# First loads queued in order of use, write-backs later, and the first V product contraction-outer, in a hybrid encoder block on eight cores

## The chip, the cores and the metric

The kernel runs on all 8 cores of one Trainium2 chip. Every core computes an eighth of the tokens and needs nothing from the others. The metric is the device time in microseconds (us) of the slowest core, as the median of several runs. A profiled execution has a trace of its own; the rows below are from that trace, on the slowest core (core 0).

## The reference

The input has 4 sequences of 8192 tokens and 1024 channels. One layer computes:

```python
h = rmsnorm(x, norm1_g)
p = einsum('bsd,de->bse', h, w_in)            # 2560 columns: B, C, x~ | u, v, 512 each
y_a = B * causal_depthwise_conv(C * x~, conv_w)        # width 3
v = layernorm(v, gmlp_ln_g, gmlp_ln_b)
y_b = u * spatial_gating(v, gmlp_ws, gmlp_bs)          # 128x128 position mixing per head
y = concat(rmsnorm(y_a), rmsnorm(y_b))
x = x + y @ w_out
h2 = rmsnorm(x, norm2_g)
x = x + relu(h2 @ w_up)**2 @ w_down           # 1024 -> 4096 -> 1024
out = rmsnorm(x, final_g)
```

All inputs are float32; the kernel multiplies in bfloat16.

## The kernel before

Each core has 4096 tokens in eight tiles of 512 (`NMT`), handled in four groups (`NGRP`) of two tiles, mA and mB. The tokens are stored transposed, channels on the partitions: a tile X is 128 partitions x 8 chunks k x 512 tokens in float32, 2 MB, in one of three buffers (tile m in buffer m modulo 3). `load_x` brings it in four pieces of 512 KB.

The weights come in 12 pieces through a ring of four SBUF buffers (`RING`, 2 MB of bfloat16 each, piece i in slot i modulo 4): 0 is V (half a piece), 1 holds B and C, 2 holds x~ (called X) and U, 3 is w_out, and then UP0, DN0, ... UP3, DN3. In group 0 a weight is read in float32 from its input and cast to bfloat16 by a DMA issued from POOL (`cast_piece_to_ring`, L386, and for pieces 1 and 2 in quarters of 256 columns, `cast_quarter`, L372). It is then written back in bfloat16 to a scratch in HBM by a DMA issued from SP (`save_piece`, L380). From group 1 on, SP loads it from there (`load_piece`, L396). A slot may only be filled again when the matmuls that read it and the write-back are done.

A tile passes these stages. `stage0`: squares on ACT (L425), adds on DVE (L427), a sum over the partitions on PE, Ln and Exp on ACT (L415, L417) and eight multiplications on DVE, which write HT chunk by chunk (L445). `stage1_v`: four accumulations of eight matmuls, one per 128 tokens and per bank of PSUM, then sums and squares for the layer norm on ACT (L500, L503) and VH (L523). `stage1_conv`: for each of four channel chunks c the products C, X and B, eight matmuls each; Z, YA on DVE and ACT; POOL copies the last two columns of Z for the next tile (L560). `halo_stage` computes the two columns of Z ahead of the core's first token, with 64 small matmuls on 32 columns. `stage1_su`: for each c the S product (position mixing, needs VH) and the U product. Then `y_norm`, `out_proj`, `norm2`, and four times `ffn_up` and `ffn_down` for both tiles, and `final`. "The front" in the text below is the work of group 0 up to the last S product of mB.

What runs in which order on an engine isn't written by hand. `Sched.add` notes each operation with what it reads and writes, an estimated duration and a priority; `Sched.schedule` is a list scheduler, which gives each operation a bottom level (the longest chain of estimated durations behind it), then takes for each engine, among what is ready at that time in its model, the one with the lowest `prio` number and then the highest bottom level. Each engine then executes its list strictly in order, POOL and SP with their DMA issues too, and waits at each operation for the semaphores that it needs. So a change of an estimated duration can move any operation of the program.

All of it is emitted by `pe_group` for PE (one line for all matmuls, L356). At the start, before: the cast of V; three quarters that wait for V (a token `tokv`); three more that wait for those (`toks`); two more and w_out that wait for those (`toks1`). SP issues the small tables, tile 0 and whatever else is ready; tile 1 waits for the first three quarters.

## Time and profile before

| | us |
|---|---|
| median of 3 runs (1418.55 to 1419.46) | 1418.76 |
| span of the profiled execution, slowest core (0) | 1418.0 |
| spans of the eight cores | 1406.8 to 1418.0 |
| PE busy in that span | 1336.8 (94%) |
| DVE, ACT, POOL busy | 561.8, 610.7, 24.3 |
| DMA bytes moved (bfloat16 side of casts) | 156.26 MB |

A row of the table of windows gives, for a stretch of the span, the busy time of each engine with the number of instructions, then the granted clock of TensorE (1.00 is 2.4 GHz, 0.50 is 1.2 GHz), the mean busy share of the 16 DMA engines, and the GB/s that they moved, counted on the side that is written. The share can pass 1, since packets of two queues overlap. PEld, the weight loads, runs beside PE. In a timeline row the first number is the start in us, the second the time to the end; brackets at the end hold the engine's idle time before it and what ended it.

### The profile page before, as it was taken

What the parts mean: (1) busy time and instruction counts of PE and PEld (TensorE: products, weight loads), DVE (VectorE), ACT (ScalarE), POOL (GpSimd) and SP (SyncE); (2) the same over time, 40 slices, a digit from 0 to 9 for tenths busy, and PEclk for the clock granted to TensorE, in tenths of its full rate; (3) what the DMA queues carried; (4) which work ended last, traced back from release to release, by engine and by line L of the source; (5) the groups of instructions that cost most, each with busy time, mean ns of one, the idle gap of its engine ahead of it and who ended that gap; (6) DMA issues with size and microseconds to landing.
All of it is one profiled execution on the core that took longest, in us unless ns stands there. A gap on an engine that the chain in (4) does not pass through costs nothing.

```text
span 1418.0 us, 18208 instructions; the slowest of 8 cores (1406.8 to 1418.0 us)
## 1 busy us (share of the span) xinstructions
PE 1336.8 (94%) x6384; PEld 602.9 (43%) x6384; DVE 561.8 (40%) x915; ACT 610.7 (43%) x1093; POOL 24.3 (2%) x54
## 2 busy tenths in 40 slices
PE   1689999999999899999999999999999989999996
PEld 0234444444444344444444444444444434444442
DVE  3156631302475743112257562131147564311215
ACT  2434553153564471432555354415356436143252
POOL 1100000000000000000000000000000000000000
PEclk9899999999999999999999999999999999999998
DMA  9999975652173212210336311121117221131003
GB/s 219 156 215 188 209 159 134 171 135 74 60 259 115 103 60 68 110 60 30 120 117 239 119 60 60 60 86 63 60 60 238 102 77 60 61 118 60 0 1 119
DMA packets 39241, 156.26 MB, mean 110 GB/s; under 512 B 2288, under 2 KB 15728, under 8 KB 33520
## 3 DMA queue, kind: packets, MB, share of 16 engines
q1 hardware_dynamic: 20432, 130.98, 26.1%
q0 software_dynamic: 18720, 24.12, 11.5%
q8 instruction: 53, 0.87, 0.3%
q14 instruction: 36, 0.29, 0.1%
HBM read 138.31 MB, written 40.89 MB: 126 GB/s over the span
## 4 chain that ended last, share of the span: by engine, by line
PE 90%; DMA 4%; DVE 4%; issue 2%; ACT 0%; POOL 0%; DVEq 0%; ACTq 0%; POOLq 0%
PE PS L356 90%; DMA RING<-w_in 4%; DVE ATY L445 1%; DVE HT L445 1%; DVE X L445 1%; DVE SQ L427 0%; DVE T L580 0%; ACT SQ L425 0%; POOL RING L372 0%; ACT RS L415 0%; DVE X L645 0%; ACT RS L417 0%; DVEq L253 0%; DVEq L297 0%; DVE X L608 0%
## 5 line engine op out<-in xcount | busy, mean ns | idle before, releaser
L356 PE MATMUL PS<-HT,RING 128*128 128x512 bf16 x3072 | 682.6, 380 | 12.7 <-DMA RING<-w_in 11.4
L356 PE MATMUL PS<-ATY,RING 128*128 128x512 bf16 x2560 | 573.3, 382 | 16.4 <-DVE ATY L445 15.9
L356 PEld LDWEIGHTS PS<-HT,RING 128*128 128x128 bf16 x3072 | 300.2, 98 | 375.0 <-issue 16.7
L645 DVE TENSOR_TENSOR X<-PS,X 128x512 f32<-128x512 f32 x256 | 176.8, 691 | 553.3 <-PE PS L356 553.2
L356 PEld LDWEIGHTS PS<-ATY,RING 128*128 128x128 bf16 x2560 | 251.5, 98 | 323.5 <-issue 27.6
L629 ACT ACTIVATE RL<-PS 128x512 f32<-128x512 f32 x256 | 151.9, 597 | 430.5 <-PE PS L356 429.9
L425 ACT ACTIVATE SQ<-X 128x512 bf16<-128x512 f32 x192 | 115.9, 625 | 147.9 <-DVE X L645 47.2
L632 ACT ACTIVATE ATY<-RL 128x512 bf16<-128x512 f32 x256 | 158.9, 630 | 19.8
L445 DVE SCALAR_TENSOR_TENSOR HT<-X,PRM,RS 128x512 bf16<-128x512 f32 x128 | 86.2, 746 | 72.4 <-ACT RS L417 72.1
L356 PE MATMUL PS<-RING,HT 128*128 128x512 bf16 x256 | 62.3, 398 | 15.4 <-DVE HT L445 15.4
L427 DVE TENSOR_TENSOR SQ<-SQ 128x512 bf16<-128x512 bf16 x96 | 40.6, 423 | 72.3 <-ACT SQ L425 72.3
L608 DVE TENSOR_TENSOR X<-PS,X 128x512 f32<-128x512 f32 x64 | 42.7, 687 | 29.6 <-PE PS L356 29.5
L356 PE MATMUL PS<-SQ,ONESD 128*128 128x512 bf16 x96 | 37.1, 390 | 14.9 <-DVE SQ L427 14.9
L356 PEld LDWEIGHTS PS<-RING,HT 128*128 128x128 bf16 x256 | 25.7, 102 | 48.1 <-issue 21.2
L445 DVE SCALAR_TENSOR_TENSOR X<-X,PRM,RS 128x512 f32<-128x512 f32 x64 | 43.1, 746 | 6.5 <-ACT RS L417 6.2
L500 ACT ACTIVATE RL<-PS 128x512 f32<-128x512 f32 x32 | 19.0, 595 | 59.1 <-PE PS L356 59.1
L434 ACT ACTIVATE SQ<-YB 128x512 bf16<-128x512 f32 x32 | 19.0, 624 | 41.7 <-PE PS L356 34.5
L415 ACT ACTIVATE RS<-PS,EPST 128x512 f32<-128x512 f32 x40 | 27.3, 683 | 22.0 <-PE PS L356 21.9
L541 ACT ACTIVATE CT<-PS 128x512 f32<-128x512 f32 x32 | 18.9, 592 | 36.7 <-PE PS L356 20.0
L543 DVE TENSOR_TENSOR Z<-PS,CT 128x512 f32<-128x512 f32 x32 | 21.8, 689 | 28.5 <-PE PS L356 20.0
L549 DVE SCALAR_TENSOR_TENSOR YA<-Z,PRM,YA 128x512 f32<-128x512 f32 x32 | 23.6, 747 | 15.0 <-ACT YA L546 15.0
L546 ACT ACTIVATE YA<-Z,PRM 128x512 f32<-128x512 f32 x32 | 22.7, 718 | 9.7 <-DVE Z L543 9.3
(56 smaller groups left out, 337.3 us busy)
## 6 DMA issues: line engine op xcount, KB each, us to landing
RING<-sc_up SPq DMA_DIRECT2D x12, 2048.0 KB, 7.8
RING<-sc_dn SPq DMA_DIRECT2D x12, 2048.0 KB, 7.9
X<-xT SPq DMA_DIRECT2D x32, 512.0 KB, 12.5
oT<-X SPq DMA_DIRECT2D x32, 512.0 KB, 4.4
RING<-w_up POOLq DMA_DIRECT2D x4, 2048.0 KB, 18.7
sc_up<-RING SPq DMA_DIRECT2D x4, 2048.0 KB, 6.9
RING<-w_down POOLq DMA_DIRECT2D x4, 2048.0 KB, 16.4
sc_dn<-RING SPq DMA_DIRECT2D x4, 2048.0 KB, 9.5
```

The source lines that it names most:

```text
L356: ins = e.matmul(o, lhsT=l, rhs=r, start=st, stop=sp)
L415: S.add("act", lambda e: e.activation(out=out_ap, in_=in_ap, func=AF.Ln, bias=EPST[:, :], scale=1.0), reads=reads + [("const",)], writes=[ ...
L425: S.add("act", lambda e, c=c: e.activation(out=SQ[:, c, :], in_=src[:, c, :], func=AF.Square), reads=[src_keys[c]], writes=[("SQ", c)], pr ...
L427: S.add("dve", lambda e, j=j: e.tensor_tensor(out=SQ[:, 2 * j, :], in0=SQ[:, 2 * j, :], in1=SQ[:, 2 * j + 1, :], op=ALU.add), reads=[("SQ" ...
L445: S.add(eng, lambda e, k=k: e.scalar_tensor_tensor(out=out_fn(k), in0=src_fn(k), scalar=pcol(gbase, k), in1=RS[slot][:, :], op0=ALU.mult, ...
L543: S.add("dve", lambda e, c=c, ci=ci, bX=bX: e.tensor_tensor(out=Z[:, c, 2:2 + MT], in0=PS[bX][:, :], in1=CT[ci][:, :], op=ALU.mult), reads ...
L546: S.add("act", lambda e, c=c: e.activation(out=YA[:, c, :], in_=Z[:, c, 2:2 + MT], func=AF.Identity, scale=pcol(CW, 3 * c + 2)), reads=[(" ...
L549: S.add("dve", lambda e, c=c: e.scalar_tensor_tensor(out=YA[:, c, :], in0=Z[:, c, 1:1 + MT], scalar=pcol(CW, 3 * c + 1), in1=YA[:, c, :], ...
L608: S.add("dve", lambda e, dc=dc, bank=bank: e.tensor_tensor(out=X[xb][:, dc, :], in0=PS[bank][:, :], in1=X[xb][:, dc, :], op=ALU.add), read ...
L629: S.add("act", lambda e, ri=ri, bank=bank: e.activation(out=RL[ri][:, :], in_=PS[bank][:, :], func=AF.Relu), reads=[("ps", bank)], writes= ...
L632: S.add("act", lambda e, ri=ri, fc=fc: e.activation(out=AT[:, fc, hm * MT:(hm + 1) * MT], in_=RL[ri][:, :], func=AF.Square), reads=[("RL", ...
L645: S.add("dve", lambda e, dc=dc, bank=bank: e.tensor_tensor(out=X[xb][:, dc, :], in0=PS[bank][:, :], in1=X[xb][:, dc, :], op=ALU.add), read ...
```

## The change

- At the start SP issues, in a fixed order (`seq`): prm, the four pieces of tile 0, the halo's input XH, the two halves of wst, bsf. Then tile 1, which waits for the second cast quarter. Tile 2's load waits for the last HT chunk of tile 0's `norm2`.
- POOL casts, in a fixed order, V in two halves over the contraction (which wait for the second piece of tile 0), the eight quarters without tokens between them, and w_out.
- The write-back of V waits for the last quarter, those of pieces 1 and 2 for w_out.
- For tile 0, V is computed contraction-outer: for each k, four matmuls into four banks. k 0 to 3 need the first half of V, k 4 to 7 the second.
- The halo product is split in two by channel chunks, with a bank each.
- A Square on ACT that needs only a constant is put first.
- The planner's model: a DMA's estimated time is 3.0 us plus bytes/300 GB/s (before 4.0 plus bytes/80 GB/s) for the bottom level; in the run of the model each queue moves one DMA after another, at 283 GB/s (POOL) or 340 GB/s, slower while the other queue is busy; an issue takes 0.5 or 1.0 us; between two PE operations there is no latency. `seq` operations of an engine keep the order in which they were added.

The diff, cut to its core:

```diff
     def add(self, eng, fn, reads=(), writes=(), dma_key=None, ..., prio=1, seq=False):
             if dma_key is not None:
-                dur = 4.0 + nbytes / 80e3
+                dur = 3.0 + nbytes / 300e3
...
+            seqs = {e: [o for o in self.by_eng[e] if o.seq] for e in ENGS}
+            seq_at = {e: 0 for e in ENGS}
+            q_free = {e: 0.0 for e in ENGS}
+
+            def allowed(e, op):
+                return not op.seq or seqs[e][seq_at[e]] is op
...
-                    lst = ready[e]
+                    lst = [o for o in ready[e] if allowed(e, o)]
...
-                op.finish = st + op.dur
-                t_free[op.eng] = st + (0.1 if op.dma_key is not None else op.dur)
+                if op.dma_key is not None:
+                    t = max(q_free[op.eng], st + 1.5)
+                    other = max(q_free[q] for q in ENGS if q != op.eng)
+                    left = op.nbytes / (283e3 if op.eng == "pool" else 340e3)
+                    shared = max(0.0, min(other - t, 2.0 * left))
+                    t += shared + left - shared / 2.0
+                    q_free[op.eng] = t
+                    op.finish = t + 0.5
+                    t_free[op.eng] = st + (1.0 if op.eng == "pool" else 0.5)
+                else:
+                    op.finish = st + op.dur
+                    t_free[op.eng] = op.finish
...
-                    rt = op.finish + lat
+                    rt = op.finish + (0.0 if op.eng == "pe" and sc.eng == "pe" else lat)
...
         def halo_stage():
...
-            pe_group(bank2, mms, reads=[("VH", 1)] + wk(1, (2, 3)) + wk(2, (0, 1)))
+            for hc in range(2):
+                bank2 = alloc_bank()
...
+                pe_group(bank2, mms, reads=[("VH", 1)] + wk(1, (2 + hc,)) + wk(2, (hc,)))
...
         def stage1_v(m):
...
+            if m == 0:
+                banks = [alloc_bank() for _t in range(4)]
+                for k in range(8):
+                    pe_group(banks, [(PS[banks[t]][:, :], HT[:, hm, k, t * 128:(t + 1) * 128], WV[:, k, 0:512],
+                                      k == 0, k == 7) for t in range(4)],
+                             reads=[("HT", hm, k), ("Wq", 0, k // 4)])
...
-        cast_piece_to_ring(0, dur=wv, tok=tokv[0])
-        for j, (i, q) in enumerate(((2, 0), (1, 2), (1, 0))):
-            cast_quarter(i, q, dur=w0, reads=tokv, tok=toks[j])
-        for j, (i, q) in enumerate(((2, 1), (1, 3), (1, 1))):
-            cast_quarter(i, q, dur=w1, reads=toks, tok=toks1[j])
-        for (i, q) in ((2, 2), (2, 3)):
-            cast_quarter(i, q, dur=w2, reads=toks1)
-        save_piece(1)
-        save_piece(2)
-        cast_piece_to_ring(3, dur=w2, reads=toks1)
...
-        load_x(0)
-        load_x(1, reads=toks)
+        S.add("sp", ... out=PRM[:, :], in_=prm_d ..., nbytes=26624, prio=0, seq=True)
+        load_x(0, seq=True)
+        S.add("sp", ... out=XH, in_=xh ..., prio=0, seq=True)
+        S.add("sp", ... out=WSF[0] ..., seq=True)
+        S.add("sp", ... out=WSF[1] ..., seq=True)
+        S.add("sp", ... out=BSF[:, :, :], in_=bsf_d ..., seq=True)
+        for kh in range(2):
+            S.add("pool", lambda e, kh=kh: e.dma_start(out=RING[0][:, 4 * kh:4 * kh + 4, 0:512],
+                                                       in_=pieces[0][2][:, 4 * kh:4 * kh + 4, :]),
+                  reads=[("X", 0, 2)], writes=[("Wq", 0, kh)], dma_key=("cast", 0, kh),
+                  nbytes=4 * 128 * 4 * 512, prio=0, seq=True)
+        for (i, q) in ((2, 0), (1, 2), (1, 0), (2, 1), (1, 3), (1, 1), (2, 2), (2, 3)):
+            cast_quarter(i, q)
+        load_x(1, reads=[("Wq", 1, 2)])
+        save_piece(0, after=[("Wq", 2, 3)])
+        cast_piece_to_ring(3, seq=True)
+        save_piece(1, after=[("W", 3)])
+        save_piece(2, after=[("W", 3)])
...
+        S.add("act", lambda e: e.activation(out=LNB[:, 0:1], in_=EPST[:, :], func=AF.Square),
+              reads=[("const0",)], writes=[("LNB",)], n=1, prio=0)
...
             if not last:
-                load_x(mA + 2)
+                load_x(mA + 2, reads=[("HT", 0, 7)] if g == 0 else ())
```

## Rows read from the trace of the kernel before

**Rows 1.** From the page: costliest groups; busy, mean ns, idle before and its releaser

```profile
L356 PE MATMUL PS<-HT,RING 128*128 128x512 bf16 x3072 | 682.6, 380 | 12.7 <-DMA RING<-w_in 11.4
L356 PE MATMUL PS<-ATY,RING 128*128 128x512 bf16 x2560 | 573.3, 382 | 16.4 <-DVE ATY L445 15.9
```

**Rows 2.** Windows by stage: length, then PE, PEld, DVE, ACT, POOL; PEclk, DMA share, GB/s

```profile
0.00:34.00 34.00, 3.69 (x21) 1.29 (x22) 11.85 (x29) 8.12 (x14) 3.83 (x8) 1.00 0.96 220
...
82.30:89.00 6.70, 0.00 (x0) 0.00 (x0) 6.47 (x10) 1.69 (x3) 0.18 (x1) 0.80 1.15 196
...
134.80:426.60 291.80, 288.75 (x1369) 130.59 (x1364) 112.00 (x181) 130.77 (x229) 6.13 (x9) 0.99 0.58 151
426.60:491.10 64.50, 59.63 (x307) 26.94 (x305) 42.47 (x70) 28.30 (x57) 1.25 (x5) 1.00 0.30 112
...
1396.20:1418.00 21.80, 8.03 (x35) 3.23 (x33) 14.50 (x24) 5.49 (x9) 0.00 (x0) 0.76 0.52 193
```

**Rows 3.** Chain that ended last, in order of time: start, duration, what

```profile
1.58 22.16 DMA RING<-w_in
...
26.02 20.24 DMA RING<-w_in
...
46.79 15.45 DMA RING<-w_in
...
89.09 45.71 PE PS L356 x208
...
154.85 271.71 PE PS L356 x1269
```

**Rows 4.** Timeline of SP's DMA issues

```profile
3.39 6.45 SPq L403 DMA_DIRECT2D X<-xT  x8
...
84.67 0.33 SPq L380 DMA_DIRECT2D sc_xu<-RING  x1
...
148.45 0.32 SPq L380 DMA_DIRECT2D sc_dn<-RING  x1
```

**Rows 5.** Timeline of POOL, casts of w_in

```profile
24.29 2.62 POOL L372 DMA_DIRECT2D RING<-w_in  x3 [21.71 <-DMA RING<-w_in]
...
68.77 1.76 POOL L372 DMA_DIRECT2D RING<-w_in  x2 [19.35 <-DMA RING<-w_in]
```

**Rows 6.** Timeline of the start: first and last square pair, HT, V

```profile
17.01 1.15 ACT L425 ACTIVATE SQ<-X 128x512 bf16<-128x512 f32 x2 [8.87 <-DMA X<-xT]
...
24.00 1.15 ACT L425 ACTIVATE SQ<-X 128x512 bf16<-128x512 f32 x2 [0.65 <-DMA X<-xT]
...
28.02 5.39 DVE L445 SCALAR_TENSOR_TENSOR HT<-X,PRM,RS 128x512 bf16<-128x512 f32 x8 [2.34 <-ACT RS L417]
...
33.66 9.49 PE L356 MATMUL PS<-RING,HT 128*128 128x512 bf16 x32 [7.25 <-DVE HT L445]
```

**Rows 7.** Windows of the start, columns as in Rows 2

```profile
20.00:24.00 4.00, 0.58 (x1) 0.11 (x2) 1.01 (x3) 1.29 (x3) 0.00 (x0) 1.00 1.02 317
44.00:51.00 7.00, 6.18 (x29) 2.48 (x26) 0.66 (x4) 3.67 (x8) 2.63 (x3) 1.00 0.33 52
62.00:66.00 4.00, 3.52 (x13) 1.31 (x14) 0.02 (x1) 0.00 (x0) 0.00 (x0) 0.51 1.45 197
66.00:70.00 4.00, 4.00 (x77) 2.66 (x75) 1.16 (x3) 1.37 (x3) 1.23 (x2) 1.00 0.48 156
```

**Rows 8.** DMA queue of POOL in 24 to 47 us: packets, MB written, share

```profile
q0 software_dynamic: 3120, 1.57, 62.0%
```

**Rows 9.** Timeline of PE: behind the idle stretch, and a long run

```profile
89.09 3.57 PE L356 MATMUL PS<-RING,HT 128*128 128x512 bf16 x8 [6.80 <-DVE HT L445]
...
440.34 20.88 PE L356 MATMUL PS<-HT,RING 128*128 128x512 bf16 x96
```

**Rows 10.** DMA issues: count, KB each, us from issue to landing

```profile
sc_v<-RING SPq DMA_DIRECT2D x1, 1024.0 KB, 14.1
...
RING<-sc_up SPq DMA_DIRECT2D x12, 2048.0 KB, 7.8
```

More of the change, by code:

```diff
@@ L27 @@
     __slots__ = ("eng", "fn", "dma_key", "deps", "needs_inc", "sem", "semval", "waits",
-                 "idx", "dur", "preds", "succs", "npred", "ready_t", "start", "finish", "bl", "prio")
+                 "idx", "dur", "seq", "nbytes", "preds", "succs", "npred", "ready_t", "start", "finish", "bl", "prio")
     def __init__(self, eng, fn, dma_key, idx, dur):
@@ L358, in pe_group @@
             dur = 0.03 + sum(max(r.shape[-1], 64) for (_o, _l, r, _a, _b) in mms) / 2300.0
-            S.add("pe", fn, reads=reads, writes=[("ps", bank)], dur=dur, prio=prio)
+            banks = bank if isinstance(bank, list) else [bank]
+            S.add("pe", fn, reads=reads, writes=[("ps", b) for b in banks], dur=dur, prio=prio)
         def wk(slot, qs=(0, 1, 2, 3)):
@@ L374, in cast_quarter, with save_piece @@
                   reads=list(reads), writes=[("Wq", slot, q)] + ([tok] if tok else []),
-                  dma_key=("cast", i, q), nbytes=4 * 128 * 8 * 256, dur=dur)
-        def save_piece(i):
+                  dma_key=("cast", i, q), nbytes=4 * 128 * 8 * 256, dur=dur, prio=0, seq=True)
+        def save_piece(i, after=()):
             name, sc, src, n = pieces[i]
@@ L380, in save_piece, with cast_piece_to_ring @@
             S.add("sp", lambda e: e.dma_start(out=sc, in_=RING[slot][:, :, 0:n]),
-                  reads=wk(slot), writes=[("scr", i)], dma_key=("wsave", i), nbytes=2 * 128 * 8 * n)
-        def cast_piece_to_ring(i, dur=None, reads=(), tok=None):
+                  reads=wk(slot) + list(after), writes=[("scr", i)], dma_key=("wsave", i), nbytes=2 * 128 * 8 * n)
+        def cast_piece_to_ring(i, dur=None, reads=(), tok=None, seq=False):
             name, sc, src, n = pieces[i]
@@ L397, in load_piece, with load_x @@
                   reads=[("scr", i)], writes=wk(slot), dma_key=("wl", slot), nbytes=2 * 128 * 8 * n)
-        def load_x(m, reads=()):
+        def load_x(m, reads=(), seq=False):
             xb = m % 3
@@ L486, in halo_stage @@
-            S.add("dve", lambda e: e.tensor_copy(out=Z[:, :, 0:2], in_=ZH[:, :, HW - 2:HW]),
-                  reads=[("YB", 3)], writes=[("Z", c) for c in range(4)])
+            for hc in range(2):
+                bank2 = alloc_bank()
+                mms = []
+                for c2 in range(2):
+                    c = 2 * hc + c2
+                    for k in range(8):
+                        mms.append((PS[bank2][:, 2 * HW * c2:2 * HW * c2 + HW],
+                                    WBC[:, k, 512 + c * 128:512 + (c + 1) * 128], HH[:, k, :], k == 0, k == 7))
+                    for k in range(8):
+                        mms.append((PS[bank2][:, 2 * HW * c2 + HW:2 * HW * (c2 + 1)],
+                                    WXU[:, k, c * 128:(c + 1) * 128], HH[:, k, :], k == 0, k == 7))
+                pe_group(bank2, mms, reads=[("VH", 1)] + wk(1, (2 + hc,)) + wk(2, (hc,)))
+                psv = PS[bank2][:, 0:4 * HW].rearrange("p (c j) -> p c j", c=2)
+                S.add("act", lambda e, psv=psv, hc=hc: e.activation(out=CH[:, 2 * hc:2 * hc + 2, :],
+                                                                    in_=psv[:, :, 0:HW], func=AF.Identity),
+                      reads=[("ps", bank2)], writes=[("CH", hc), ("YB", 2)])
+                S.add("dve", lambda e, psv=psv, hc=hc: e.tensor_tensor(
+                    out=ZH[:, 2 * hc:2 * hc + 2, :], in0=psv[:, :, HW:2 * HW], in1=CH[:, 2 * hc:2 * hc + 2, :],
+                    op=ALU.mult),
+                    reads=[("ps", bank2), ("CH", hc), ("YB", 2)], writes=[("ZH", hc), ("YB", 3)])
+                S.add("dve", lambda e, hc=hc: e.tensor_copy(out=Z[:, 2 * hc:2 * hc + 2, 0:2],
+                                                            in_=ZH[:, 2 * hc:2 * hc + 2, HW - 2:HW]),
+                      reads=[("ZH", hc), ("YB", 3)], writes=[("Z", 2 * hc), ("Z", 2 * hc + 1)])
@@ L492, in stage1_v @@
             banks = []
-            for t in range(4):
-                bank = alloc_bank()
-                banks.append(bank)
-                pe_group(bank, [(PS[bank][:, :], HT[:, hm, k, t * 128:(t + 1) * 128], WV[:, k, 0:512],
-                                 k == 0, k == 7) for k in range(8)],
-                         reads=[("HT", hm, k) for k in range(8)] + wk(0))
+            if m == 0:
+                banks = [alloc_bank() for _t in range(4)]
+                for k in range(8):
+                    pe_group(banks, [(PS[banks[t]][:, :], HT[:, hm, k, t * 128:(t + 1) * 128], WV[:, k, 0:512],
+                                      k == 0, k == 7) for t in range(4)],
+                             reads=[("HT", hm, k), ("Wq", 0, k // 4)])
+            for t in range(4):
+                if m == 0:
+                    bank = banks[t]
+                else:
+                    bank = alloc_bank()
+                    banks.append(bank)
+                    pe_group(bank, [(PS[bank][:, :], HT[:, hm, k, t * 128:(t + 1) * 128], WV[:, k, 0:512],
+                                     k == 0, k == 7) for k in range(8)],
+                             reads=[("HT", hm, k) for k in range(8)] + wk(0))
                 r1, r2 = nxt("rl", 3), nxt("rl", 3)
@@ L677, in build_program @@
[L677 to L681 removed]
+        S.add("sp", lambda e: e.dma_start(out=PRM[:, :], in_=prm_d), writes=[("prm",)], dma_key=("misc", 0),
+              nbytes=26624, prio=0, seq=True)
```

47 lines of the change are left out of this document (17 added, 30 removed).

## Prediction

> **What bounds the kernel now.** I read the page first: PE is busy 94% of the 1418.0 us span, and PE's waits are put to a cast of w_in (11.4 us) and to norms [rows 1]; in the steady part no matmul waits for a weight load. Then the table of windows by stage [rows 2]: from 134.8 us on PE idles 3.1 us up to 426.6 us, 4.9 us at the first change of group (the two others are like it), 13.8 us in the tail. All idle that can be had in quantity is in the first 89 us: 34.0 us hold 3.69 us of PE work, and 82.3 to 89 none. So PE binds the steady part, and something else the start. The chain of waits names it [rows 3]: casts of w_in into RING to 23.74 us, from 26.02 to 46.26, from 46.79 to 62.24.
>
> The two issuing queues show how [rows 4, 5]. POOL casts V, waits 21.71 us for it, casts three quarters, waits as long, casts three more, waits 19.35, casts the last two. SP sends eight X pieces at 3.39: tile 0, and also tile 2, whose buffer is free but which is wanted only by the next group. XU is written back at 84.67, and as that needs the whole piece, all of w_in is in SBUF only then. Tile 0's first piece reaches ACT at 17.01, the last at 24.00, HT is written from 28.02, V's matmuls start at 33.66 [rows 6].
>
> **The supply, in bytes** (a cast counted on its float32 side). Until 84.67 us this core moved w_in 10.5 MB, three X tiles 6.3, small tables 0.9, write-backs of V and BC 3.15: 20.9 MB in 81 us. Between the batches the engines nearly stand: DMA shares of 0.33 over 7 us and 0.48 over 4 us are worth 4.7 + 2.1 = 6.8 us [rows 7]. Without them it is 20.9 MB in 74 us, 282 GB/s. The price by queue comes out lower, as packets of two queues overlap: in 24 to 47 us q0 took 62.0% of 23 us for 3.14 MB read, 220 GB/s [rows 8].
>
> **The change, part by part.**
>
> 1. *Tile 2's load* waits for the second norm of tile 0: 2.1 MB leave the start. *Write-backs* come after the last quarter or after OUT: 3.15 MB leave. At 282 GB/s that is 18.6 us of supply.
>
> 2. *Casts back to back.* The pauses go: 6.8 us. POOL issues eleven casts at some 0.88 us each (2.62 for three [rows 5]), 10 us, quicker than they drain; its other work, the copies of Z, is wanted only by tile 1's convolution. V is cast in two halves, held until half of tile 0 has landed, which puts X ahead of V. Last quarter: 84.7 - 18.6 - 6.8 = **59.3 us**. From the front: start at 3 us, then 15.6 MB (X0, tables, w_in, X1): at 282 GB/s 58.3 us, at 240 68, at 310 53. I take 59.3, between 53 and 67.
>
> The Trainium skill ("DMA: Bandwidth & Descriptors", Specifications) puts the HBM limit of a core at about 358 GB/s; by it the 15.6 MB would take 44 us, an estimate, and the last quarter would land at 47. The mean pace of this start is far from it, so it is a rival below and no term here.
>
> 3. *Tile 0 first.* X0 now stands behind the 26 KB of prm only. While X pieces landed in 20 to 24 us the engines moved 317 GB/s [rows 7]; at about 300, X0's 2.1 MB takes 7 us, so its last piece lands at about 10.5 instead of 24.0. From there to V it was 9.66 us [rows 6]; contraction-outer V needs only the first HT, so seven of eight multiplications (5.39 us for eight) leave the path, and V can start at 10.5 + 4.9 = 15.4. It then follows the second half of V, about 20 us. Its 32 matmuls took 9.49 us from cold [rows 6]; V ends about 26 us against 43.15. The price: all four banks finish together, so ACT's eight reads of them start behind V and not beside it, and VH comes some 3.5 us later relative to V's end. Its user, the S product, stands behind the convolution (20 us of cover). Banks that V still holds can stop the second convolution chunk a few us, while it waits for quarters anyway.
>
> 4. *Halo in two parts*: the same 64 small matmuls, one more ACT and two more DVE pieces, under 1 us, off the path. *The early Square* brings the table load ahead of the first X. Both: 0.
>
> 5. *Tile 0's convolution* follows the quarters. X1 (2.1 MB) shares the engines from the second quarter on and lands near 45 us; with the 9.66 us of the norm, HT of tile 1 is ready near 55. The sixth quarter, the last that the convolution needs, lands two quarters (4 us each) before 59.3: 51.5; the last two B products (16 matmuls at 0.2175 us, from 96 in 20.88 [rows 9]) end at 55. Left for PE are tile 1's V and convolution and both S and U parts. Before, the 45.7 us from 89.09 [rows 3] held all of it but two U products (16 matmuls, 3.5 us) and half of the S products (32 of a quarter of the columns, 1.7 us); 1.8 us of it was low clock (eight matmuls in 3.57 us behind the idle stretch instead of 1.74 [rows 9]). So 45.7 + 3.5 + 1.7 - 1.8 = 49.1 us, and the front ends at 55 + 49.1 = **104.1 us** against 134.8: 30.7 us gained. The idle from 82.3 on is in this: PE waited there for tile 1's norm, and here X1 comes ahead of what PE does next.
>
> 6. *The planner's prices* (DMA times, a queue model, no latency from PE to PE) change the order on every engine in the whole program. The trace of before does not show the new order. It cannot give back more than the idle that is there (about 5 us at each change of group, and the tail is a chain of dependencies); it can cost what a badly placed wait costs, 6.7 us idle and 1.8 us of low clock by the one at 82.3. I take 0, nearest to the 4.9 us that three groups lose under the old order too; bounds -5 and +9.
>
> 7. *Where the deferred bytes go.* Behind 59 us come OUT and the write-back of V (5.3 MB at 282: to 78), then three write-backs beside the cast of UP0, which lands by 107 if it gets half. FFN starts 20 us behind the front, as before (134.8 to 154.85 [rows 3]), at 124. DN0 comes behind UP0, beside X2 and one write-back: about 140. It is wanted after two FFN-up passes (128 matmuls, 27.8 us), at 152. So 12 us of cover where there were 34 (DN0 was in by 148.45 [rows 4], wanted at 182.6). Cost 0; beyond the cover each us late costs one.
>
> **Sum**: 1418.0 - 30.7 = 1387.3 us for the profiled span; the median of the runs lies 0.8 us above that span. I predict **1388 us**. With the last quarter at 53, 1381; at 67, 1396.
>
> **Rivals.**
>
> *A. The supply is faster.* With descriptors always waiting, the engines never run dry, and PE binds from tile 0's V on: 26 + 96 matmuls (20.9) + 49.1 = 96 us or less: 1374 to 1380. For it: 197 GB/s of bfloat16, 394 of float32, in 62 to 66 us with nearly only casts left [rows 7]. Against: the 220 GB/s of [rows 8], with full queues too.
>
> *B. The bytes bind, not the queueing.* Casts with 1 KB rows keep 220 GB/s wherever they stand: w_in 48 us, X0, tables and X1 another 16 to 18: last quarter at 67 to 69, front at 112 to 114, 1396 to 1398. The same comes if UP0 or DN0 is late by 10 us beyond its cover. For it: DMA share 0.96 in the first 34 us [rows 2]; V's write-back took 14.1 us beside three quarters, for 1 MB [rows 10]. The Trainium skill ("DMA: Bandwidth & Descriptors", Issuing engines are not separate DMA queues) says that transfers from different queues run on the same engines and interleave, so moving a write-back only moves the meeting; that row agrees.
>
> *C. The new order stalls PE in the steady part once or twice*, 8.5 us each by the row at 82.3: 1397 to 1405.
>
> *D. Slower than before.* The same mechanism everywhere: lower DMA prices take priority from the instructions that free weight buffers, and each group gets such waits. One in each of four groups costs 34 us and undoes the gain; from there on the kernel is slower, 1422 and above. Against it: later loads land in 7.8 us [rows 10] and have FFN passes of 27.8 us as cover.
>
> *E. X0 is held as before* by casts that share its engines, and only part 1 is won, 18.6 us: 1400. Against: V is now issued only after half of X0 has landed.
>
> **How the numbers follow.** Forecast with its bounds (1380 to 1396) 0.60; A 0.10; B 0.13; C 0.09; E 0.03; D 0.04; within 0.2% (2.8 us, about what a measurement of this kernel can tell from no change) 0.01. The range, 1376 to 1401, leaves out D, no change, the slow half of C and the fast half of A. Faster 0.95, same 0.01, slower 0.04.
>
> **What would show it.** Right: POOL's casts in one run without waits, from some 7 to 18 us; ACT's first Square of X near 6, the last near 10; V's matmuls from about 15; no DMA share far under 0.9 up to 59 us; the front's end near 104; about 5 us of idle at each change of group, as in [rows 2]. Wrong: the last quarter past 67; a wait of PE for RING behind 105 us (part 7); new PE idle behind the front (part 6).

## The result, and the profile after

The changed kernel takes 1406.4 us (median) beside 1418.65 for the kernel before on the same chip, ratio 0.9905 [0.9889, 0.9922]. By the ratio the gain is 13 us where 30.7 were forecast, and the time lies above the range. The profiled execution spans 1405.8 us on core 2, against 1418.0. Some executions of these eight-core programs are disturbed on one die and take visibly longer; they are left out of every ratio, and the medians given in us move by 1.6 us at most where one contains such an execution.

The page's costliest groups after, columns as in [rows 1]:

```profile
L379 PE MATMUL PS<-HT,RING 128*128 128x512 bf16 x3009 | 679.7, 381 | 39.7 <-ACT RS L439 23.2
L379 PE MATMUL PS<-ATY,RING 128*128 128x512 bf16 x2508 | 562.4, 379 | 4.3 <-DVE ATY L469 1.5
```

Against [rows 1] the second line has lost its 15.9 us of idle behind ATY, and the first has a new releaser, RS, an ACT instruction of a norm, with 23.2 us. So something was won in the steady part, and something lost to a norm. The windows by stage, columns as in [rows 2], find the place:

```profile
0.00:34.00 34.00, 16.14 (x95) 7.26 (x97) 12.31 (x29) 11.74 (x28) 9.72 (x15) 1.00 1.03 177
34.00:60.00 26.00, 14.25 (x97) 6.68 (x96) 8.60 (x20) 11.71 (x25) 0.37 (x2) 0.87 1.16 187
89.00:135.00 46.00, 45.26 (x231) 20.30 (x235) 32.13 (x51) 21.53 (x36) 2.83 (x6) 1.00 1.04 177
157.00:186.00 29.00, 3.63 (x9) 1.13 (x10) 6.02 (x10) 7.87 (x15) 0.00 (x0) 0.59 0.92 248
...
426.60:491.10 64.50, 63.84 (x333) 28.64 (x338) 44.71 (x74) 30.03 (x59) 1.45 (x6) 1.00 0.29 111
```

The first 34 us hold 16.14 us of PE work, not 3.69; the first change of group idles 0.7 us, not 4.9; but from 157 to 186 us PE works 3.63 us out of 29, where before it was busy throughout. ACT's timeline there, and then PE's:

```profile
145.68 0.60 ACT L667 ACTIVATE RL<-PS 128x512 f32<-128x512 f32 x1 [0.30 <-PE PS L379]
146.37 0.63 ACT L670 ACTIVATE ATY<-RL 128x512 bf16<-128x512 f32 x1
176.45 1.15 ACT L449 ACTIVATE SQ<-X 128x512 bf16<-128x512 f32 x2 [29.45 <-DMA X<-xT]
177.50 0.67 ACT L439 ACTIVATE RS<-PS,EPST 128x512 f32<-128x512 f32 x1
...
183.74 1.55 ACT L667 ACTIVATE RL<-PS 128x512 f32<-128x512 f32 x3
```

```profile
178.32 3.57 PE L379 MATMUL PS<-HT,RING 128*128 128x512 bf16 x8 [21.73 <-ACT RS L439]
185.94 14.37 PE L379 MATMUL PS<-HT,RING 128*128 128x512 bf16 x57 [4.05 <-DVE HT L469]
```

ACT started the first FFN pass (Relu at 145.68, square at 146.37), and then stood 29.45 us at a Square of tile 2 (SQ<-X) whose data had not come. Behind it in ACT's list stood the Ln of tile 1's second norm (177.50) and the further Relus, none of which needs tile 2. The chain of waits names what the Square waited for, and SP's timeline why so long:

```profile
117.54 38.48 DMA RING<-w_up
...
156.09 0.32 SPq L404
...
156.93 22.14 DMA X<-xT
```

```profile
59.78 0.62 SPq L404 DMA_DIRECT2D sc_v<-RING  x1
...
110.69 0.32 SPq L404 DMA_DIRECT2D sc_up<-RING  x1
133.06 0.32 SPq L404 DMA_DIRECT2D sc_dn<-RING  x1
156.09 0.32 SPq L404 DMA_DIRECT2D sc_up<-RING  x1
156.50 2.63 SPq L427 DMA_DIRECT2D X<-xT  x4
```

Tile 2's load was free to go when tile 0's second norm was done; DVE's HT row, "135.72 5.38", ends at 141.1 us. It stood on SP behind the write-back of UP1, which waited for UP1's cast, issued at 117.54 and landed at 156. Then it took 22 us beside the next cast.

Landmarks of the whole, from POOL's casts and SP's ring loads, each with the row's start (core 0 before, core 2 after; the last column, core 1, is a kernel described below):

| | before | after | after, tile 2's squares late (e3) |
|---|---|---|---|
| UP1's cast (first U products of mB done) | 135.10 | 117.54 | 121.10 |
| DN1's cast (first `out_proj` of mB done) | 171.37 | 144.40 | 147.96 |
| UP2's cast (first FFN-up of mB done) | 199.64 | 202.15 | 176.23 |
| UP2's load, group 1 | 533.89 | 534.06 | 509.25 |
| the same, group 2 | 870.45 | 866.00 | 840.45 |
| the same, group 3 | 1208.71 | 1198.68 | 1172.44 |
| span | 1418.0 | 1405.8 | 1379.6 |

At UP1's cast 17.6 us are won, at DN1's 27.0; by UP2's all of it and 2.5 more is gone; from then on 2.3, 4.6, 5.6 and 2.2 us come back, one by one, in the later groups and the tail. Each column is the slowest core of one execution, and the cores differ: over all eight, DN1's cast came at 162.1 to 171.4 before, 142.4 to 145.5 after and 142.6 to 148.3 in e3. A difference between two columns can so be off by some us.

### The profile page after: what moved, and what is told of

Its sections match the earlier page's. It is cut to its first block, busy times and chain, and to the rows that moved or that the text cites. A ratio compares the mean times of both kernels' runs of the same rounds, so it can differ in the third digit from the quotient of the medians.

```text
span 1405.8 us, 18071 instructions; the slowest of 8 cores (1392.3 to 1405.8 us)
## 1 busy us (share of the span) xinstructions
PE 1325.3 (94%) x6258; PEld 600.2 (43%) x6384; DVE 560.3 (40%) x917; ACT 609.4 (43%) x1095; POOL 25.4 (2%) x55
## 4 chain that ended last, share of the span: by engine, by line
PE 84%; DMA 10%; DVE 2%; issue 2%; ACT 1%; POOL 0%; SPq 0%; DVEq 0%; ACTq 0%; POOLq 0%
PE PS L379 84%; DMA X<-xT 4%; DMA RING<-w_up 3%; DMA RING<-w_in 2%; DMA oT<-X 1%; DVE X L469 1%; DVE ATY L469 0%; ACT SQ L449 0%; POOL RING L396 0%; ACT RS L441 0%; ACT RS L439 0%; DVE HT L469 0%; DVE X L683 0%; DVE SQ L451 0%; DVE X L646 0%
## 5 line engine op out<-in xcount | busy, mean ns | idle before, releaser
L379 PE MATMUL PS<-HT,RING 128*128 128x512 bf16 x3009 | 679.7, 381 | 39.7 <-ACT RS L439 23.2
L379 PE MATMUL PS<-ATY,RING 128*128 128x512 bf16 x2508 | 562.4, 379 | 4.3 <-DVE ATY L469 1.5
L379 PE MATMUL PS<-SQ,ONESD 128*128 128x512 bf16 x93 | 29.5, 389 | 17.6 <-DVE WST L726 15.8
L458 ACT ACTIVATE SQ<-YA 128x512 bf16<-128x512 f32 x32 | 19.6, 623 | 27.5 <-DVE YA L595 26.7
## 6 DMA issues: line engine op xcount, KB each, us to landing
RING<-w_up POOLq DMA_DIRECT2D x4, 2048.0 KB, 23.2
```

Of the source, the lines that this page charges most:

```text
L379: ins = e.matmul(o, lhsT=l, rhs=r, start=st, stop=sp)
L458: S.add("act", lambda e, c=c: e.activation(out=SQ[:, c, :], in_=src[:, c, :], func=AF.Square), reads=[src_keys[c]], writes=[("SQ", c)], pr ...
```

## The experiments

All are timed beside the kernel before. "Saved" is (1 - ratio) x 1419 us. Most intervals reach 2 to 5 us of saving to either side; that of e5 reaches 6, those of e10 and e12 reach 12 and 14.

| kernel | ratio [95%] | saved, us |
|---|---|---|
| after | 0.9905 [0.9889, 0.9922] | 13 |
| e1: after, tile 2 loaded behind the last quarter | 0.9731 [0.9708, 0.9754] | 38 |
| e2: after, UP1's write-back behind tile 2's load | 0.9803 [0.9776, 0.983] | 28 |
| e3: after, tile 2's squares held back | 0.9738 [0.9711, 0.9765] | 37 |
| e4: before, with the changed planner alone | 0.981 [0.9788, 0.9832] | 27 |
| e5: after, with the old planner | 1.0058 [1.0013, 1.0102] | -8 |
| e6: before, no latency from PE to PE | 0.9831 [0.9812, 0.985] | 24 |
| e7: before, only the DMA price | 1.014 [1.0122, 1.0157] | -20 |
| e8: before, only the queue model | 1.0119 [1.0095, 1.0142] | -17 |
| e9: e3, V contraction-inner | 0.972 [0.9703, 0.9737] | 40 |
| e10: e3, tile 2 loaded in the start | 0.9796 [0.9713, 0.988] | 29 |
| e11: e3, pauses between the casts | 0.9723 [0.9699, 0.9748] | 39 |
| e12: e3, tile 1 behind the fifth quarter | 0.9784 [0.9684, 0.9883] | 31 |
| e13: e3, old latency from PE to PE | 0.9875 [0.9841, 0.991] | 18 |
| e14: e3, write-backs early | 0.975 [0.9724, 0.9776] | 35 |
| e15: e4, tile 2 out of the start | 0.9798 [0.9771, 0.9825] | 29 |
| e16: e3, casts and V both as before | 0.9718 [0.9691, 0.9745] | 40 |
| e17: e3, halo whole | 0.9732 [0.9716, 0.9747] | 38 |
| e18: e3, V's weights not behind tile 0 | 0.977 [0.9755, 0.9784] | 33 |

### What took the gain away: e1, e2, e3

My theory: the order, that is ACT's list with tile 2's squares so early, and SP's list with the load behind a write-back. The rival: the supply as such (bytes that the start no longer moves must be moved later, and bind there). e1 loads tile 2 behind the last quarter:

```diff
+        load_x(2, reads=[("Wq", 2, 3)])
         cast_piece_to_ring(3, seq=True)
...
-                load_x(mA + 2, reads=[("HT", 0, 7)] if g == 0 else ())
+                load_x(mA + 2) if g > 0 else None
```

> The changed kernel with one edit: tile 2's load waits for the last cast quarter (near 60 us) and no longer for tile 0's second norm. Theory (order): what ate the gain is one wait of ACT. The squares of tile 2 stand on ACT ahead of the Ln of tile 1's second norm and of the FFN's Relus, and X2 came at 176 us; with X2 in SBUF by 80 us that wait (29.5 us on ACT, 21.7 + 4.1 us on PE) goes, the cast of UP2 is issued near 173 us instead of 202, and the time is 1377 to 1382. Rival (supply): from 110 to 180 us the DMA engines are full with the deferred write-backs and casts, and PE would then wait for UP1 or DN1 instead: 1398 or above, with PE waits put to w_up or w_down.

e2 leaves the load's wait as it is and lets UP1's write-back wait for it:

```diff
-                return cast_piece_to_ring(i)
+                return cast_piece_to_ring(i, save=i != 6)
...
                 load_x(mA + 2, reads=[("HT", 0, 7)] if g == 0 else ())
+                if g == 0:
+                    save_piece(6, after=[("X", 2, 6)])
```

> The changed kernel with one edit: on SP the write-back of UP1 stands behind tile 2's load and not ahead of it; the load still waits for tile 0's second norm. In the changed kernel that norm is done at 141 us, but the load is issued at 156.5, when the cast of UP1 has landed. Theory (order, with the queue's head as part of it): X2 is issued at 141 and lands at 158 to 165, ACT waits some 12 us less, PE some 15 us less: 1389 to 1394. If the wait for the norm alone were the cause, or X2 lands as late as before for want of bandwidth: 1402 to 1406.

e3 leaves the load late and only lets tile 2's squares wait until the first output of tile 0's last FFN-up pass:

```diff
-                              reads=[src_keys[c]], writes=[("SQ", c)], prio=0)
+                              reads=[src_keys[c]] + list(late), writes=[("SQ", c)], prio=0)
...
-            slot = rms_stats(X[xb], xk, 8, ONESD)
+            slot = rms_stats(X[xb], xk, 8, ONESD, late=[("ATY", 0)] if m == 2 else ())
```

> The changed kernel with one edit: the squares of tile 2 also wait for the first output of tile 0's last FFN-up pass, so that on ACT they stand behind the FFN's Relus; the load of X2 stays where it is, near 156 us. Theory (order): the late load costs nothing when nothing early waits for it; PE's wait at 157 us goes, 1377 to 1383, the same as with the early load. Rival (supply): the engines are full whenever X2 is loaded, PE then waits for weights: 1398 or above.

Measured: 1381.93, 1392.14 and 1382.11 us; all as the order theory said. e3 decides it: its load leaves at "157.51", 1 us later than in the kernel after, and the hole is gone. The window of e3, columns as in [rows 2]:

```profile
157.00:186.00 29.00, 29.00 (x136) 13.16 (x135) 5.55 (x9) 14.52 (x24) 0.87 (x1) 1.00 1.03 230
```

The bytes moved are as many (230 GB/s beside 248), so the supply rival falls: a late load costs nothing if no early instruction stands behind it. In e2 the load leaves at 142.29, and 14 us come back; so of the 24 to 25 us some 14 are the place on SP. The rest is the transfer beside the casts: in e2 ACT still stands 11.39 us at tile 2's squares, and PE idles 9.0 us.

### What the planner gave: e4 to e8, e13

e4 is the kernel before with the three planner edits and nothing else; e6 to e8 take one each:

```diff
-                dur = 4.0 + nbytes / 80e3
+                dur = 3.0 + nbytes / 300e3          # e4, e7
...
-                t_free[op.eng] = st + (0.1 if op.dma_key is not None else op.dur)
+                    (the queue model of the change)   # e4, e8
...
-                    rt = op.finish + lat
+                    rt = op.finish + (0.0 if op.eng == "pe" and sc.eng == "pe" else lat)   # e4, e6
```

> The kernel before with the planner's part of the change alone (DMA prices, queue model, issue times, no latency from PE to PE); loads, casts, write-backs, V and halo as before. Between the landmarks of the weight buffers the changed kernel's later groups are shorter by 4.6 and 5.6 us, the first change of group by 2.3 and the tail by 2.2, some 14 us in all. If these come from the planner's order, this kernel shows them: 1404 to 1410, unless its start gets worse. If they come from the start (another phase of queues and clock), the later groups keep their lengths of 336.6 and 338.3 us: 1416 to 1420.

> The kernel before with one part of the planner's change: no latency from PE to PE in its model. Theory (sums): with 0.2 us the model puts eight matmuls between any two of the four matmuls of a norm's sum, which stretches each norm's chain by up to 6 us; without it they stand back to back, and PE's waits for the normalized tiles (ATY, HT: 31.3 us in all before) go in every group. 1395 to 1407. If the DMA prices or the queue model order the later groups: 1416 to 1421.

> The kernel before with one part of the planner's change: a DMA's estimated time is 3.0 us plus bytes/300 GB/s, used for the bottom level and, without queues, for its end. Theory (sums): the order at the changes of group stays in the main as it was, 1412 to 1421. If the prices carry the gain of 27 us: 1392 to 1400.

> The kernel before with one part of the planner's change: the model of the two DMA queues and of the issue times, with the old prices in the bottom level and 0.2 us between PE operations. It moves most on SP and ACT. Theory (sums): little at the changes of group, some gain at the start, where the model now knows that quarters land one after another and puts tile 1's V behind the convolution: 1405 to 1418. If the queue model carries the gain: 1392 to 1400.

Measured: e4 1392.31, better than I expected; e6 1396.37, as its theory said; e7 and e8, 20 and 17 us *slower* than before, both missed. So one line alone, the latency of PE to PE, is worth 24 us, nearly the 27 of all three. What it does is in PE's timeline. Before, four sums of a norm:

```profile
106.65 0.38 PE L356 MATMUL PS<-SQ,ONESE 128*128 128x512 bf16 x1
106.86 1.89 PE L356 MATMUL PS<-HT,RING 128*128 128x512 bf16 x8
108.59 0.38 PE L356 MATMUL PS<-SQ,ONESE 128*128 128x512 bf16 x1
...
112.47 0.38 PE L356 MATMUL PS<-SQ,ONESE 128*128 128x512 bf16 x1
```

and in e6:

```profile
104.37 1.03 PE L356 MATMUL PS<-SQ,ONESE 128*128 128x512 bf16 x4
```

With 0.2 us between one PE operation and the next that accumulates on it, the planner had something else ready first and put eight matmuls in between, 1.94 us per sum. The four sums before end 6.2 us after the first begins (112.47 + 0.38 - 106.65), in e6 1.03 us; each such norm was so some 5 us later than it could be, and where the norm is what PE waits for next, PE idles. Windows over the three changes of group, before and then, at the same place between the landmarks, e3:

```profile
426.00:491.00 65.00, 60.23 (x316) 27.30 (x315) 42.97 (x71) 28.51 (x58) 1.25 (x5) 1.00 0.31 115
790.00:860.00 70.00, 65.35 (x321) 29.27 (x320) 46.07 (x75) 34.62 (x61) 0.88 (x3) 0.98 0.25 91
1130.00:1200.00 70.00, 65.41 (x313) 28.98 (x312) 42.71 (x68) 33.82 (x57) 0.70 (x2) 0.95 0.25 91
```

```profile
405.00:466.00 61.00, 61.00 (x325) 27.28 (x323) 41.22 (x68) 30.02 (x59) 1.43 (x6) 1.00 0.29 104
766.00:830.00 64.00, 63.62 (x319) 28.56 (x318) 43.51 (x72) 32.54 (x58) 0.70 (x2) 1.00 0.26 99
1101.00:1164.00 63.00, 62.62 (x315) 28.12 (x314) 39.06 (x64) 31.25 (x53) 0.70 (x2) 1.00 0.27 101
```

Before idles 4.8, 4.7 and 4.6 us there, and its clock reads 0.98 and 0.95 in two of them; e3 0, 0.4 and 0.4, at 1.00. From one UP2 landmark to the next before idles 4.9, 5.1 and 5.1 us, e3 2.9, 0.8 and 1.6. In group 0 the whole planner does the like: e4 is free of the 6.8 us of idle at 82.3 and of 2.6 us ahead of 154.85, with low clock behind each, and reaches UP2 11.9 us earlier than before (187.78 against 199.64), with the old start. The latency line alone does less there: e6 still idles 6.08 us for tile 1's norm, up to 86.16, and reaches UP2 at 194.03.

e7 shows the other side. Its ATY idle is gone too (0.2 us), but a new order makes PE wait elsewhere:

```profile
404.21 0.59 PE L356 MATMUL PS<-SQ,ONESD 128*128 128x512 bf16 x1 [3.04 <-DVE SQ L427]
416.15 9.39 PE L356 MATMUL PS<-HT,RING 128*128 128x512 bf16 x32 [6.63 <-ACT VH L523]
441.30 3.61 PE L356 MATMUL PS<-RING,HT 128*128 128x512 bf16 x16 [1.34 <-DVE HT L445]
```

The prices do not add: -20 and -17 alone, 24 for the latency, 27 for the three together. Why the price and the queue model, harmful alone, take nothing away beside the latency stays open. e13 puts the old latency back into e3:

```diff
-                    rt = op.finish + (0.0 if op.eng == "pe" and sc.eng == "pe" else lat)
+                    rt = op.finish + lat
```

> The kernel after with tile 2's squares held back (1382.11 and 1380 us beside the last runs), but with the planner's old latency of 0.2 us between two instructions of TensorE. Theory (that latency makes the planner put eight matmuls between the sums of a norm, and each norm is then late by some 5 to 8 us, as in the kernel before, where one line took 24 us off): 1398 to 1410. Rival (with the queue model and the new start the order comes out well without it): 1381 to 1388.

Ratio 0.9875, 19 us of e3's 37 gone: as the theory said, the line is worth nearly as much in the new start. In its trace 5.6 us go by UP2's cast (181.87), then 5.5, 7.0, 5.3 and 2.3 in the groups and the tail (25.7 us between the two profiled spans, where the ratios give 19); a sum of a norm waits again, and PE then for the norm:

```profile
728.41 0.38 PE L379 MATMUL PS<-SQ,ONESD 128*128 128x512 bf16 x1 [2.03 <-DVE LNB L556]
...
733.60 10.48 PE L379 MATMUL PS<-HT,RING 128*128 128x512 bf16 x39 [3.08 <-ACT RS L439]
```

### What the new start gave: e5, e9 to e12, e14 to e18

e5 is the kernel after with the three planner lines as before (the diff of e4 backwards):

> The changed kernel with the planner's three parts undone (old DMA prices, no queue model, 0.2 us between PE operations); fixed issue order, casts, late write-backs, V and halo stay. Theory (two parts that add): the loads alone bring the last quarter to about 60 us, but the old model believes that all quarters land together and puts halo and convolution between the steps of V, so PE waits in its order; the later groups keep the old lengths (336.6 and 338.3 us between the casts' landmarks). 1405 to 1418. If the new start by itself were worth the 30 us that were forecast, whatever the order: 1385 to 1392.

It was *slower* than before, ratio 1.0058; both expectations were too low. Its V's write-back leaves at 62.07, so all of w_in is in within 3 us of the forecast, and yet nothing is won: the old planner puts the small halo products ahead of matmuls of V that could run, and PE waits in them, with 8 of V's 32 matmuls done by 51.23 us (timeline of e5):

```profile
34.37 1.01 PE L369 MATMUL PS<-VH,RING 128*128 128x32 bf16 x32 [7.62 <-DMA RING<-w_in]
51.23 1.02 PE L369 MATMUL PS<-VH,RING 128*128 128x32 bf16 x32 [14.14 <-DMA RING<-w_in]
```

With the changed planner the new start is worth 10 us (e4 27, e3 37), by the two intervals give or take 5. To see which edit, each was undone alone in e3.

V contraction-inner (e9, `if m == 0:` made false at both places), casts in three batches that wait for each other (e11), both (e16), and the halo product in one piece (e17):

```diff
-            cast_quarter(i, q)
+            cast_quarter(i, q, reads=after[(i, q)])      # e11, e16: the batch before
...
-                pe_group(bank2, mms, reads=[("VH", 1)] + wk(1, (2 + hc,)) + wk(2, (hc,)))
+            pe_group(bank2, mms, reads=[("VH", 1)] + wk(1, (2, 3)) + wk(2, (0, 1)))      # e17
```

> The kernel after with tile 2's squares held back (1382.11 us in the run before), and V of tile 0 contraction-inner again: it waits for all eight rows of HT and for both halves of its weights. Theory (TensorE then waits for the fifth weight quarter at 53 us anyway, which the contraction-outer form cannot bring forward): 0 to +2 us, 1381 to 1384. Rival (the contraction-outer V carries part of the gain, the time between the first and the last HT row, 5.4 us): 1386 to 1388.

> The same base, with the three batches of weight quarters waiting for each other's end as they did in the kernel before; the loads of X stay as after. Theory: each of two boundaries ahead of the fifth quarter costs a landing and a new start, some 2 us, so the fifth quarter is later by 4 us, the last by 6: +4 to +5, 1385 to 1388. Rival (the pauses were full of other transfers, and casting back to back brings nothing): 1381 to 1383.

> The same base as the others, with both edits undone that cost nothing one by one: the batches of quarters wait for each other, and V of tile 0 is contraction-inner. Theory (neither carries any of the gain, alone or together): 1379 to 1383. Rival (each covers for the other): 1386 to 1390.

> The kernel after with tile 2's squares held back (0.9738 of before), and the halo product in one piece again, so that its first half cannot run before the fifth quarter has landed. Theory (with tile 2's load, the write-backs, the casts' pauses and V found to carry 2 us or less each, the halo in two parts carries the rest, since the convolution of two thirds of the channels can go on while the fifth quarter is awaited): +4 to +8 us, ratio 0.976 to 0.979. Rival (the convolution is not what TensorE waits for, and tile 0 ahead of V's weights carries the rest): within 2 us, 0.972 to 0.9755.

1380.74, 1380.04, ratio 0.9718, and 1382.35: none costs anything that can be measured. In e9 and e16 the theory's number came, in e11 and e17 the rival's (1380.74 and 1380.04 lie up to 1 us below the ranges named). The reason that e11's rival gives, pauses full of other transfers, is not what its trace shows (window, columns as in [rows 2]):

```profile
22.00:26.00 4.00, 4.00 (x15) 1.61 (x14) 3.70 (x9) 0.00 (x0) 2.64 (x3) 1.00 0.04 2
```

In this pause the DMA engines stand, 2 GB/s, and PE is at work. The last quarter lands at 69.9 us, 6.5 later than in e3, and in e16 at 71.3, and the time is the same. e9 shows why V's form is free: V runs from 24.92, 4.2 us later than in e3, and then

```profile
46.23 6.49 PE L379 MATMUL PS<-HT,RING 128*128 128x512 bf16 x16 [8.40 <-DVE Z L514]
52.55 0.96 PE L379 MATMUL PS<-VH,RING 128*128 128x32 bf16 x32
```

PE waits for the halo's Z and meets the second halo product at 52.55, e3 at 52.89. What V starts earlier is waited away there.

Four moves of transfers: tile 2's load back in the start (e10), tile 1's behind the fifth quarter (e12), the write-backs as early as they can (e14), and V's weights not held behind tile 0 (e18):

```diff
+        load_x(2, seq=True)                                   # e10, behind bsf
...
-        load_x(1, reads=[("Wq", 1, 2)])
+        load_x(1, reads=[("Wq", 1, 3)])                       # e12
...
-        save_piece(0, after=[("Wq", 2, 3)])
+        save_piece(0)                                         # e14; pieces 1 and 2 too
...
-                  reads=[("X", 0, 2)], writes=[("Wq", 0, kh)], dma_key=("cast", 0, kh),
+                  writes=[("Wq", 0, kh)], dma_key=("cast", 0, kh),      # e18
```

> The same base, with tile 2's load put back in the start, right behind the small loads on SP and ahead of all weights but the first. Theory (the fifth quarter sets the start; 1 MB of tile 2 shares the lines with it and the order of the rest stays): later by 4 to 7 us, 1386 to 1389. Rival 1 (the end of the whole start's bytes sets it): the same bytes come ahead of the last quarter, too, so also +4 to +7; the two are told apart by which quarter TensorE waits for longest. Rival 2 (the start hides behind V and the halo and the load costs nothing there): 1381 to 1384.

> The same base, with tile 1's load waiting for the fifth quarter (the two halves of the halo product are then loaded first), not for the second one. Theory: the fifth quarter lands 4 to 6 us earlier, TensorE is without gaps from 48 rather than 53.7 us, 1375 to 1379. Rival (tile 1's norm is then late and its sums come between V's steps, so that the gain is lost on ScalarE): 1382 to 1388.

> The same base; the write-backs of V, BC and XU issue when their weights have landed, as before, not behind the last quarter and OUT; the order on every computing engine is the same to the instruction. They move 1 + 2 + 2 MB (estimate: 3 to 7 us of each core's lines per MB from the casts' rates in this trace), of which only V's lies ahead of the fifth quarter. Theory (the start waits for the fifth quarter): +2 to +5, 1383 to 1387. Rival (writes find room beside the casts): 1380 to 1382.

> The same base, with V's weights not waiting for tile 0's third quarter: all transfers start at once and share the lines, as in the kernel before. Theory (tile 0 first is what starts V at 20.7 us and not at 32.6, and V's start moves all that follows on TensorE up to the fifth quarter): +4 to +8 us, ratio 0.976 to 0.979. Rival (the fifth quarter sets the start, and it lands earlier by what the lines are not idle ahead of V's weights): -3 to +1 us, 0.971 to 0.9745.

e10 took 1387.1 us, 5 more than e3, as its theory said, with a wide interval; the second halo product starts at 61.83, not 52.89. But the quarters were to tell its theory from rival 1, and PE waits longest for V's weights, not for the fifth quarter (2.56 us at 61.83):

```profile
27.25 9.61 PE L379 MATMUL PS<-RING,HT 128*128 128x512 bf16 x32 [8.80 <-DMA RING<-w_in]
```

e14 lost 2, inside the noise, which decides for neither side. e12 brought the second halo product 7 us forward, to 45.85, and was no faster, ratio 0.9784: tile 1's norm comes late, and PE waits for its squares at 70.42. My theory that the fifth quarter alone sets the start falls with it; in this order tile 1 must be early as well.

e18 took 1387.65, 4 to 5 more, the number of its theory: tile 0's statistics reach PE at 19.79, not 16.15, and V starts at 24.32. But V's start cannot be the reason, since e9 starts V at 24.92 and loses nothing. The planner gave e18 another order, and its trace shows the fault of the kernel after once more, with tile 1 in place of tile 2 (timelines of ACT and of PE):

```profile
44.61 1.15 ACT L449 ACTIVATE SQ<-X 128x512 bf16<-128x512 f32 x2 [21.28 <-DMA X<-xT]
48.88 1.02 PE L379 MATMUL PS<-VH,RING 128*128 128x32 bf16 x32 [10.02 <-DVE VH L489]
```

ACT stands 21.28 us at tile 1's first squares (in e3 6.06 us), and DVE 16.39 us at their first sum, with the rows of the halo behind it; so the first halo product runs at 48.88, in e3 at 35.16. How much of the 4 to 5 us this carries was not tried.

e15 puts the one edit that seemed largest, tile 2's load behind the last quarter, into e4, with tile 2's squares held back as in e3:

```diff
         load_x(1, reads=toks)
+        load_x(2, reads=[("Wq", 2, 3)])
```

> The kernel before with the changed planner (1392.3 us), and of the change of the start only this: tile 2's load waits for the last quarter, and its squares for the first output of tile 0's FFN. Theory (with this planner tile 2's load is the half of the start's gain that counts, as putting it back into the new start cost 5 to 6 us): 1385 to 1388. Rival 1 (the gain comes from loading tile 0 ahead of V's weights alone): 1391 to 1394. Rival 2 (the load is the whole of it): 1380 to 1383.

Ratio 0.9798 beside e4's 0.981, 2 us and inside the noise: the number of the first rival, whose reason, tile 0 ahead of V's weights, this run does not test. So a move may be worth 5 us in one order and 2 in another. Undone one by one in e3, tile 2 (5), tile 0 first (4 to 5) and write-backs (2) make 11 to 12 us, about the 10 that the start brings; but each is about the size of its noise or below it, and that the three together are all of it was not tried.

## Why the prediction was wrong, by its steps

The step that put the time above the range is the price of tile 2's moved load, in steps 1 and 7: taken at 0, it measured 24 to 25 us. Two terms of the sum were wrong besides, with opposite signs. By the landmarks, the 30.7 us of step 5 came as 17.6, the 0 of step 6 came as 9.4 us between UP1's and DN1's casts and 14.7 from UP2's cast on (e4, the planner alone, has 9.3 and 14.1 there), and between DN1's and UP2's casts the new stall took 29.5 on this core: 12.2 us are left. Of the signs that the prediction names for its being wrong, the third came, new idle of PE behind the front; it was put to part 6, not to part 7.

**Steps 1 and 2** (bytes out, casts back to back) were right in size: the last quarter was in at 59.78 us, forecast 59.3 (57.6 to 60.7 over the eight cores), and POOL issued its ten casts of w_in in one run from 10.29 to 18.9. Of HBM: the 15.6 MB took 57 us, 275 GB/s. The Trainium skill's 358 ("DMA: Bandwidth & Descriptors", Specifications), by which the prediction's estimate was 47 us, was not approached.

**Step 3** was late by 2 to 5 us: the first Square came at 7.75 and the last at 13.37 (forecast 6 and 10), V at 20.45 (15.4). PE's statistics also waited, to 15.83, for DVE's cast of wst, which now lands behind tile 0. It did not matter: e9 starts V 4.2 us later still and is as fast as e3.

**Step 5** was mis-sized, and wrong in its cause. The front, up to the last S product of mB, ended at 117.5 us, forecast 104.1; the two rows are from PE's timeline, before and after:

```profile
134.37 1.08 PE L356 MATMUL PS<-WST,VH 128*64 128x128 bf16 x32
117.11 0.41 PE L379 MATMUL PS<-WST,VH 128*64 128x128 bf16 x8
```

The step has V and the convolution of tile 0, 128 matmuls, done at 55 us. When the second halo product ran at 49.36, only 64 of them were done (counted in e3, which has the same order there), and the others need 13.9 us at 0.2175, so they could not end before some 64 us (an estimate). The 16 matmuls of `out_proj` that the new order puts into the front are 3.5 us more. The sum was too high by 3.5 us besides: behind 89.09 before had 192 of the front's 320 matmuls left, as many as tile 1's V and convolution and all U products, so the two U products that the step adds were in the 45.7 us already.

As to the cause, the front does not follow the last quarter: in e11 and e16 a last quarter 6 to 8 us later than in e3 costs nothing. Of the 27.0 us at DN1's cast e4, whose last quarter is as late as before (XU's write-back at 83.78 against 84.67), already has 11.9 (159.51), of which 9.3 lie behind UP1's cast. The idle at 82.3 that I counted as won by tile 1's earlier load is gone in e4 too, by the planner's order with the old loads. The steps that the chain of waits named [rows 3] were not what a better order would still wait for.

**Step 6**, the planner at 0 with -5 as its lower bound, failed as well, to the other side: alone it is worth 27 us. The bound was mis-sized by its own argument. I wrote that it cannot give back more than the idle, "about 5 us at each change of group", and then allowed one such 5, where there are three (14.1 us), the two stalls in group 0 (9.4 us) and the low clock behind them. The cause was to be seen: ATY with 15.9 us in [rows 1], and sums of a norm 1.94 us apart, with other work between, all over the timeline.

**Steps 1 and 7** failed together, and decided the miss, in what they left out: where the moved load stands in each engine's list. Step 7 followed UP0 (forecast by 107, its write-back left at 110.69) and DN0 (140; 133.06), and stopped one piece before UP1, whose cast landed at 156 and whose write-back stands ahead of tile 2's load on SP. And it asked when tile 2 is needed, not who stands behind its first reader: ACT's squares, behind them the Ln of tile 1's norm. Price 24 to 25 us by e1 and e3, taken at 0. The step also read 154.85 as the start of the FFN; that row is `out_proj` of mB (PS<-ATY), and the FFN's first matmuls come at 170.66, so DN0 had more cover than 12 us. Its cost of 0 for UP0 and DN0 held: PE waited for neither.

**Rival C** (the new order stalls PE once or twice) is what happened, in group 0 and not in the steady part, and three times as large as the 8.5 us that I took from the row at 82.3, because that stall was a norm and this one a transfer; and beside it stood a gain of the order that no rival held. Without the stall the time is 1382 us (e3), inside the range, but by luck: step 5 promised too much, step 6 too little, and the two partly cancel.

The fastest kernels, e1, e3, e9, e11, e16 and e17, at 1380 to 1382 us, cannot be told apart. The plainest is e1, one moved load.

## What to carry to other kernels

Where engines run a fixed list, price a moved load by three questions: what stands ahead of its issue on the queue, who reads it first, and what stands behind that reader on its engine. When an edit touches the scheduler's model, its bound is all of the idle that the order causes, summed over every repetition; look in the trace for short accumulating steps with foreign work between them. And a transfer that the chain of waits names is worth only as much as the next order would still wait for it.

## What the hardware showed that I had not expected

The DMA share is no measure of the bytes written: the first 34 us moved 177 GB/s (the side that is written) at a share of 1.03 and 89 to 135 us 177 at 1.04, while 157 to 186 us moved 248 at 0.92. Part of that is the casts, which read twice what they write: with the 2.94, 4.66 and 1.43 MB of POOL's queue counted twice, the three stretches moved 263, 278 and 298 GB/s.

A transfer issued early need not land early: UP1's cast needed 38.5 us from issue to landing beside two other casts and two write-backs, where the loads of the same piece from the scratch took 7.8 in [rows 10], at half the bytes read.
